# Stick-breaking attention: 1 - beta from a second sigmoid on ScalarE in place of VectorE's complement

## The chip, the cores and the metric

One NeuronCore of a Trainium2 chip runs the kernel. The metric is the device time of one execution, in microseconds, as the median over the runs. TensorE (PE), VectorE (DVE), ScalarE (ACT), GpSimd (POOL) and SyncE (SP) each work through a queue of their own in order and are tied together by semaphores. A wait `wait_ge(s, n)` holds everything behind it on that engine's queue.

## What is computed

The kernel is one layer of a decoder for 1024 prompt tokens and 8 samples of 8 new tokens each. The change concerns its mixer B, stick-breaking attention with 8 heads of 64. For a query q and the keys k ahead of it:

```python
z = q.k / 8 + bias[head]
beta = sigmoid(z)
a[k] = beta[k] * prod(1 - beta[k'] for k < k' < q)
o = sum(a[k] * v[k] for k < q)
```

The reference does the product as a sum of `log_sigmoid(-z)` and takes exponents at the end. The samples see 2048 cached keys in 16 pages each (through a page table) and their own new ones. The rest of the layer (projections, windowed attention, branch products, cross attention, the MLP) is left as it is.

## The kernel before

The program runs one stage after another: the input projections, the window attention, the stick-breaking stage (`stick_breaking` on TensorE, L1566), the branch products and merge with the stored gates, the output projection, the cross attention and the MLP.

**Two jobs in one loop.** The stick-breaking stage interleaves the prompt's attention with that of the samples. The prompt's work is 48 steps (`psteps`, L193): four head pairs j, and for each the query blocks i = 0 to 7 with their keys cut in rows of at most 512. The widths n of the twelve steps of a head pair are 128, 256, 384, 512, 128, 512, 256, 512, 384, 512, 512, 512; query blocks 4 to 7 take two steps each, the later keys first, and a row of the product buffer holds both. The samples' work is 16 page steps of 8 pages; three prompt steps go with one page step, and four page steps make a group of two samples. A page step's loop index is m, and t = 3m + r.

**TensorE's order in loop step t** (L1578 to L1599) is written out by hand: page scores for m when r = 0 (L1525), the scores of step t + 2 (`pair_scores`, L1453, with a mask at L1458), an early page transpose (`turn_page`, L1497; none when r = 0), the transposes of the weights of step t (`pair_turn`, L1470), a middle page transpose, the value products of step t - 1 (L1484), the sample's transposes (L1533, r = 2) or value products (L1553, r = 0), a late page transpose. All page transposes write one PSUM bank, KB: each waits until the copy of the page before it (`page_keys` on ScalarE, L1877, semaphore s_bktv) is done.

**ScalarE's order in loop step t** (L1924 to L1939): the two sigmoids of step t + 2 (`pair_sigmoid`, L1887, one per head of the pair), the early page copy, the copy of the turned weights (L1895), the middle page copy, the sample's sigmoid (L1906, r = 0) or copy (L1913, r = 2), the late page copy. The scores of a step wait until the sigmoids of the step before have read their two banks (s_bg).

**VectorE** (`pair_weights`, L2380) takes beta in `be`, writes 1 - beta into the row buffer `Qp` (`complement`, L2372), runs the product backwards over the keys with a scan per head (`remainder`, L2377), and multiplies beta with the row shifted by one key (L2392, semaphore s_ba). The samples' `new_weights` and `sample_weights` do the same for `beN` and `beS` with the rows `QN` and `QS`.

**Pages.** SyncE issues the loads of 128 key and 128 value pages in turn (L693 to L721), each with its page number read from the table first; key pages have 4 buffers, value pages 16.

**Behind the stage** VectorE merges the branch products with the gate rows (L2472 to L2483). POOL loads the gate rows into `sg`, two buffers in the region RH (L943 to L947); the first four loads are issued when the windows are done.

Of the kernel before, what the change touches and what calls it, by code (L numbers as in the profile page):

```python
# [11 lines left out]
ALU = mybir.AluOpType  # L12
# [3 lines left out]
P = 128  # L16
# [45 lines left out]
def hybrid_decoder_kernel(nc, ins, outs, scratch):  # L62
# [149 lines left out]

    def ended_before(t):

        return sum(1 for x in chain_ends if x < t)
# [14 lines left out]
    with ExitStack() as ctx:  # L230
        def sb(name, shape, dt=F32):
            return ctx.enter_context(nc.sbuf_tensor(name, shape, dt))

        def sem(name):
            return ctx.enter_context(nc.semaphore(name))
# [34 lines left out]
        sbr = sb("sbr", [P, 1])  # L270
        epsc = sb("epsc", [P, 1])
# [96 lines left out]
        Qp = cut(RX, 3072, 2, SEQ + 1)  # L368
# [158 lines left out]
        s_bq = sem("pair_complement_ready")  # L527
# [85 lines left out]
        def zbank(e):  # L613

            return bank(e)
# [168 lines left out]
        def _(gp):  # L784
# [39 lines left out]
            gp.wait_ge(s_small, 16 * 10)  # L824
            link(nc.gpsimd.memset(newmask[:, :], 0.0))
# [117 lines left out]
            for i in range(KT):  # L943
                if i >= 2:
                    gp.wait_ge(s_ml, i - 1)
                for j in range(2):
                    gp.dma_start(sg[:, i % 2, j, :], gate_rows[j, i]).then_inc(s_gl[i % 2], 16)  # L947
                if i == 2:
                    gp.dma_start(gain, norm_cross[0:1, :].to_broadcast([P, D])).then_inc(s_vgl, 16)
# [716 lines left out]
        def _(act):  # L1666
# [212 lines left out]
            def pair_sigmoid(t):  # L1879

                j, _, _, n = psteps[t]
                act.wait_ge(s_bS, t + 1)
                if t >= 3:
                    act.wait_ge(s_bt, t - 2)
                for e in range(2):
                    h = 2 * j + e
                    last = nc.scalar.activation(be[:, t % 3, e, 0:n], zbank(e)[:, 0:n], ACT.Sigmoid, bias=sbb[:, h:h + 1])  # L1887
                last.then_inc(s_bg, 1)
# [8 lines left out]
            def sample_sigmoid(k):  # L1897

                act.wait_ge(s_zq, k + 1)
                if k == 0:  # L1900
                    nc.scalar.activation(beN, bank(ZS)[:, 0:4 * NEWK].rearrange("p (g n) -> p g n", g=4), ACT.Sigmoid,
                                         bias=sbr[:, 0:1]).then_inc(s_zg, 1)
                    return
                if k >= 2:
                    act.wait_ge(s_zt, k)
                nc.scalar.activation(beS, bank(ZS)[:, :], ACT.Sigmoid, bias=sbr[:, 0:1]).then_inc(s_zg, 1)  # L1906
# [8 lines left out]
            nc.scalar.preload_act_table_set("sigmoid_and_others")  # L1915
            pair_sigmoid(0)
# [134 lines left out]
        def _(dve):  # L2051
# [319 lines left out]
            def complement(out, of):  # L2371
                return nc.vector.tensor_scalar(out, of, -1.0, 1.0, ALU.mult, ALU.add)  # L2372

# [6 lines left out]
            def pair_weights(t):  # L2380
# [6 lines left out]
                complement(Qp[:, :, at:at + n], be[:, t % 3, :, 0:n]).then_inc(s_bq, 1)  # L2387
                dve.wait_ge(s_bq, t + 1)
                for e in range(2):
                    remainder(Qp[:, e, at:at + n], n, Qp[:, e, at + n:at + n + 1]).then_inc(s_bR, 1)  # L2390
                dve.wait_ge(s_bR, 2 * (t + 1))
                nc.vector.tensor_tensor(be[:, t % 3, :, 0:n], be[:, t % 3, :, 0:n], Qp[:, :, at + 1:at + n + 1],  # L2392
                                        ALU.mult).then_inc(s_ba, 1)

            def new_weights():
                dve.wait_ge(s_zg, 1)
                complement(QN[:, :, 0:NEWK], beN).then_inc(s_zs, 1)
                dve.wait_ge(s_zs, 1)
# [6 lines left out]
            def sample_weights(m):  # L2405
# [6 lines left out]
                nc.vector.tensor_copy(row[:, 512:513], carry)  # L2412
                complement(row[:, 0:512], beS).then_inc(s_zs, 1)
                dve.wait_ge(s_zs, m + 2)
# [29 lines left out]
            nc.vector.memset(Qp[:, :, SEQ:SEQ + 1], 1.0)  # L2444
# [187 lines left out]
```

## Time and profile before

| | us |
|---|---|
| three runs: median (lowest to highest) | 2292.85 (2289.76 to 2295.64) |
| the profiled execution | 2290.4 |
| its span, first to last instruction | 2288.4 |
| TensorE busy in the span | 2103.5 (92%) |
| VectorE busy | 912.7 (40%) |
| ScalarE busy | 599.1 (26%) |
| POOL busy | 101.6 (4%) |

The mean granted clock of TensorE over the span is 0.974 of its full 2.4 GHz. The shares of the whole span are averages over stages with different limits, so a stage is read by its own stretch. In a row of waits, the engine and line that stood come first, then the line whose end released it, then the total, the count and the longest wait. In a row of the timeline, the start and the duration come first, then engine, line and operation, and in brackets the idle time before it with its releaser. RA, RQ and RO are regions of SBUF in which the tiles of this stage lie, so `be`, `Qp` and the pages all show as RA. The stick-breaking stage lies from 812 to 1126 us.

### The profile page before, as it was taken

The numbers are of one execution on the slowest core, as the hardware profiler recorded it, in microseconds if no ns is written. First come the engines' busy times: TensorE is split into PE (matmuls) and PEld (weight loads), VectorE is DVE, ScalarE is ACT, GpSimd is POOL, SyncE is SP. The second block draws the span as 40 slices with busy tenths as digits, with TensorE's granted clock in tenths as the row PEclk, the third lists the DMA queues.
The fourth block names the chain that finished last, engine by engine and source line by source line (L and its number), as shares of the span: only waits on it lengthen the run. The fifth ranks groups of instructions, "written<-read, shape, count | busy, mean of one in ns | idle before, by whom it ended". The sixth has DMA issues, their size and how long they took to land.

```text
span 2288.4 us, 32891 instructions
## 1 busy us (share of the span) xinstructions
PE 2103.5 (92%) x13864; PEld 1785.7 (78%) x13864; DVE 912.7 (40%) x1148; ACT 599.1 (26%) x953; POOL 101.6 (4%) x180
## 2 busy tenths in 40 slices
PE   6999999999986778888999996799999999999998
PEld 6999999999954655555667764498888888888886
DVE  6121111111116647776552315534443434444336
ACT  5311111111151145555310323421111111111113
POOL 3120011001020000000000000000000000000000
PEclk9999999999998889999999997999999999999999
DMA  6878773212284357777633031011111111111102
GB/s 212 268 235 272 232 258 102 57 50 67 82 303 172 139 177 228 224 229 227 192 143 115 19 110 56 1 47 37 56 38 56 37 38 37 48 45 55 38 19 78
DMA packets 146132, 274.63 MB, mean 120 GB/s; under 512 B 10921, under 2 KB 83394, under 8 KB 145218
## 3 DMA queue, kind: packets, MB, share of 16 engines
q1 hardware_dynamic: 129874, 181.50, 25.1%
q10 hardware_dynamic: 2656, 46.80, 6.1%
q0 software_dynamic: 13456, 44.23, 5.7%
q8 instruction: 110, 1.80, 0.3%
q14 instruction: 36, 0.29, 0.0%
HBM read 244.72 MB, written 73.77 MB: 139 GB/s over the span
## 4 chain that ended last, share of the span: by engine, by line
PE 80%; DVE 7%; ACT 5%; issue 3%; DMA 3%; SPq 2%; PEldq 0%; ACTq 0%; PEld 0%; DVEq 0%
PE psum L1659 14%; PE psum L996 13%; PE psum L1000 13%; PE psum L998 13%; PE psum L977 5%; PE psum L1497 2%; PE psum L1453 1%; PE psum L1346 1%; PE psum L1348 1%; PE psum L1347 1%; PE psum L1419 1%; PE psum L1525 1%; PE psum L1046 1%; PE psum L1484 1%; PE psum L1286 1%
## 5 line engine op out<-in xcount | busy, mean ns | idle before, releaser
L996 PE MATMUL psum<-h0H,w0H 128*128 128x368 f32 (+1 forms) x1080 | 239.0, 330 | 1.7 <-DVE w0L L2279 1.7
L1000 PE MATMUL psum<-h0H,w0L 128*128 128x368 f32 (+1 forms) x1080 | 237.1, 328 | 0.0
L998 PE MATMUL psum<-h0L,w0H 128*128 128x368 f32 (+1 forms) x1080 | 237.1, 328 | 0.0
L2592 DVE TENSOR_TENSOR xt<-psum,xt 128x1024 f32<-128x1024 f32 x144 | 174.6, 1221 | 138.4 <-PE psum L1659 138.4
L1659 PE MATMUL psum<-wH,hidH 128*128 128x512 f32 (+1 forms) x576 | 179.5, 393 | 11.4 <-DVE xt L2592 11.4
L996 PEld LDWEIGHTS psum<-h0H,w0H 128*128 128x128 f32 x1080 | 184.5, 188 | 2.0 <-DVE w0L L2279 2.0
L1000 PEld LDWEIGHTS psum<-h0H,w0L 128*128 128x128 f32 x1080 | 185.6, 188 | 0.0
L998 PEld LDWEIGHTS psum<-h0L,w0H 128*128 128x128 f32 x1080 | 185.6, 188 | 0.0
L1659 PE MATMUL psum<-wH,hidL 128*128 128x512 f32 (+1 forms) x576 | 177.8, 390 | 0.0
L1659 PE MATMUL psum<-wL,hidH 128*128 128x512 f32 (+1 forms) x576 | 177.4, 389 | 0.0
L2279 DVE TENSOR_TENSOR w0L<-RA,w0H 128x1024 fp32r<-128x1024 f32 x46 | 56.3, 1225 | 278.9 <-ACT w0H L1710 278.8
L1000 PE MATMUL psum<-hTH,wL 128*128 128x368 f32 x744 | 163.3, 328 | 0.0
L996 PE MATMUL psum<-hTH,wH 128*128 128x368 f32 x744 | 163.3, 328 | 0.0
L998 PE MATMUL psum<-hTL,wH 128*128 128x368 f32 x744 | 163.3, 328 | 0.0
L2583 DVE TENSOR_TENSOR PA<-PA 128x1088 f32<-128x1088 f32 x32 | 41.4, 1292 | 269.1 <-ACT PA L2037 269.1
L1979 ACT CAST wH<-PA 128x2048 fp32r<-128x2048 f32 x32 | 61.0, 1906 | 282.5 <-PE psum L1659 282.5
L1659 PEld LDWEIGHTS psum<-wH,hidH 128*128 128x128 f32 (+1 forms) x576 | 103.2, 182 | 40.7 <-DVE xt L2592 17.8
L996 PEld LDWEIGHTS psum<-hTH,wH 128*128 128x128 f32 x744 | 128.2, 188 | 2.0
L998 PEld LDWEIGHTS psum<-hTL,wH 128*128 128x128 f32 x744 | 127.9, 188 | 0.0
L1000 PEld LDWEIGHTS psum<-hTH,wL 128*128 128x128 f32 x744 | 127.9, 188 | 0.0
L1659 PEld LDWEIGHTS psum<-wL,hidH 128*128 128x128 f32 (+1 forms) x576 | 104.7, 182 | 26.6
L1659 PEld LDWEIGHTS psum<-wH,hidL 128*128 128x128 f32 (+1 forms) x576 | 104.7, 182 | 26.0
(300 smaller groups left out, 2879.8 us busy)
## 6 DMA issues: line engine op xcount, KB each, us to landing
RA<-in_cache_sb_k SPq DMA_DIRECT2D x128, 256.0 KB, 3.0
RA<-in_cache_sb_v SPq DMA_DIRECT2D x128, 256.0 KB, 3.0
RA<-in_w_in SPq DMA_DIRECT2D x46, 512.0 KB, 6.4
PA<-in_w_up SPq DMA_DIRECT2D x16, 1024.0 KB, 5.3
PA<-in_w_down SPq DMA_DIRECT2D x16, 1024.0 KB, 4.9
out<-in_cache_win_k ACTq DMA_DIRECT2D x8, 2040.0 KB, 9.3
out<-in_cache_win_v ACTq DMA_DIRECT2D x8, 2040.0 KB, 14.9
RA<-in_cache_win_k SPq DMA_DIRECT2D x26, 512.0 KB, 6.4
```

The costliest lines, as they stand in the source:

```text
L977: last = pe.matmul(out, w, rhs[:, k, a:b], start=(k == 0), stop=(k == len(lhs) - 1))
L996: pe.matmul(out, wh, rhs_high[:, k, a:b], start=(k == 0), stop=False)
L998: pe.matmul(out, wh, rhs_low[:, k, a:b], start=False, stop=False)
L1000: last = pe.matmul(out, wl, rhs_high[:, k, a:b], start=False, stop=(k == len(high) - 1))
L1046: last = pe.transpose(psum[:, at + k * P:at + k * P + n], src[0:n, k * P:(k + 1) * P], ident[0:n, 0:n])
L1286: last = pe.matmul(put(bank(4 + 2 * dst + y)[HD * e:HD * (e + 1), :]), v, pick(wU[pr][e][g]), start=first_here, stop=(g == 2 and tile == 7 ...
L1497: last = pe.transpose(bank(KB)[:, p * P:(p + 1) * P], kpg[:, n % KR, p * P:(p + 1) * P], ident[:, :])
L1659: last = pe.matmul(psum[0:n, at + 512 * b:at + 512 * b + 512], st[:, (c - 1) % 2, k, t * P:t * P + n], mv[:, k, 512 * b:512 * b + 512], st ...
L1979: nc.scalar.copy(wH[:, n % 2, :], raw[:, i % 2, :]).then_inc(s_wh, 1)
L2279: nc.vector.tensor_tensor(w0L[:, n % 2, :], w0[:, n % 2, :], w0H[:, n % 2, :].bitcast(F32), ALU.subtract).then_inc(s_wl, 1)
L2583: nc.vector.tensor_tensor(hid[:, :], hid[:, :], hid[:, :], ALU.mult).then_inc(s_hq, 1)
L2592: nc.vector.tensor_tensor(xt[0:n, t, :], psum[0:n, at:at + 1024], xt[0:n, t, :], ALU.add).then_inc(s_ev, 1)
```

## The change

VectorE's complement goes. ScalarE runs a second sigmoid on the negated score (scale -1, negated bias), from the same PSUM bank, straight into the product row. There are now two product rows for the prompt, used in turn by rows of `psteps`; the second one lies where the second buffer of gate rows will lie, so POOL loads that buffer only after the last prompt weights. A second sigmoid into a row waits until VectorE has finished the weights of the row before last. The samples are treated alike.

```diff
@@ -210,6 +210,12 @@
         _, i, lo, _ = psteps[t]
         return SEQ - P * (i + 1) + lo
 
+    row_of = [sum(1 for _, _, lo, _ in psteps[0:t] if lo == 0) for t in range(NP)]
+
+    def row_before_last_done(t):
+
+        return sum(1 for r in row_of if r <= row_of[t] - 2)
+
     def ended_before(t):
 
         return sum(1 for x in chain_ends if x < t)
@@ -268,6 +274,8 @@
         maskb = sb("maskb", [P, P], BF16)
         sbb = sb("sbb", [P, SBH])
         sbr = sb("sbr", [P, 1])
+        lessb = sb("lessb", [P, SBH])
+        lessr = sb("lessr", [P, 1])
         epsc = sb("epsc", [P, 1])
         ssq = sb("ssq", [P, len(rows)])
         rsd = sb("rsd", [P, len(rows)])
@@ -365,7 +373,7 @@
         vpg = [cut(RR, KR * SBW, 8, SBW)[:, n, :] for n in range(8)]
         vpg += [cut(RH, 4 * TOK, 8, SBW)[:, n, :] for n in range(8)]
         be = cut(RX, 0, 3, 2, 512)
-        Qp = cut(RX, 3072, 2, SEQ + 1)
+        Qp = [cut(RX, 3072, 2, SEQ + 1), cut(RH, 2 * TOK, 2, SEQ + 1)]
         ab = cut(RX, 5122, 2, 2, 512)
         abS = cut(RX, 7170, 512)
         aN = cut(RX, 7682, 512)
@@ -524,7 +532,6 @@
         s_nmk = sem("new_key_bias_ready")
         s_bS = sem("pair_scores_ready")
         s_bg = sem("pair_sigmoid_ready")
-        s_bq = sem("pair_complement_ready")
         s_bR = sem("pair_remainder_ready")
         s_ba = sem("pair_weights_ready")
         s_bt = sem("pair_weights_turned")
@@ -822,6 +829,8 @@
 
 
             gp.wait_ge(s_small, 16 * 10)
+            link(nc.gpsimd.tensor_scalar(lessb[:, :], sbb[:, :], -1.0, None, ALU.mult))
+            link(nc.gpsimd.tensor_scalar(lessr[:, :], sbr[:, :], -1.0, None, ALU.mult))
             link(nc.gpsimd.memset(newmask[:, :], 0.0))
             for group in range(4):
                 t = newmask[:, group * P:(group + 1) * P]
@@ -943,6 +952,8 @@
             for i in range(KT):
                 if i >= 2:
                     gp.wait_ge(s_ml, i - 1)
+                if i == 1:
+                    gp.wait_ge(s_ba, NP)
                 for j in range(2):
                     gp.dma_start(sg[:, i % 2, j, :], gate_rows[j, i]).then_inc(s_gl[i % 2], 16)
                 if i == 2:
@@ -1884,7 +1895,15 @@
                     act.wait_ge(s_bt, t - 2)
                 for e in range(2):
                     h = 2 * j + e
-                    last = nc.scalar.activation(be[:, t % 3, e, 0:n], zbank(e)[:, 0:n], ACT.Sigmoid, bias=sbb[:, h:h + 1])
+                    nc.scalar.activation(be[:, t % 3, e, 0:n], zbank(e)[:, 0:n], ACT.Sigmoid, bias=sbb[:, h:h + 1])
+                done = row_before_last_done(t)
+                if done:
+                    act.wait_ge(s_ba, done)
+                at = row_at_q(t)
+                for e in range(2):
+                    h = 2 * j + e
+                    last = nc.scalar.activation(Qp[row_of[t] % 2][:, e, at:at + n], zbank(e)[:, 0:n], ACT.Sigmoid,
+                                                bias=lessb[:, h:h + 1], scale=-1.0)
                 last.then_inc(s_bg, 1)
 
             def pair_turned(t):
@@ -1898,12 +1917,17 @@
 
                 act.wait_ge(s_zq, k + 1)
                 if k == 0:
-                    nc.scalar.activation(beN, bank(ZS)[:, 0:4 * NEWK].rearrange("p (g n) -> p g n", g=4), ACT.Sigmoid,
-                                         bias=sbr[:, 0:1]).then_inc(s_zg, 1)
+                    new = bank(ZS)[:, 0:4 * NEWK].rearrange("p (g n) -> p g n", g=4)
+                    nc.scalar.activation(beN, new, ACT.Sigmoid, bias=sbr[:, 0:1])
+                    nc.scalar.activation(QN[:, :, 0:NEWK], new, ACT.Sigmoid, bias=lessr[:, 0:1], scale=-1.0).then_inc(s_zg, 1)
                     return
                 if k >= 2:
                     act.wait_ge(s_zt, k)
-                nc.scalar.activation(beS, bank(ZS)[:, :], ACT.Sigmoid, bias=sbr[:, 0:1]).then_inc(s_zg, 1)
+                nc.scalar.activation(beS, bank(ZS)[:, :], ACT.Sigmoid, bias=sbr[:, 0:1])
+                if k >= 2:
+                    act.wait_ge(s_za, k)
+                nc.scalar.activation(QS[:, (k - 1) % 2, 0:512], bank(ZS)[:, :], ACT.Sigmoid, bias=lessr[:, 0:1],
+                                     scale=-1.0).then_inc(s_zg, 1)
 
             def sample_turned(k):
                 act.wait_ge(s_zt, k + 1)
@@ -1913,6 +1937,7 @@
                 nc.scalar.copy(dst, src).then_inc(s_ze, 1)
 
             nc.scalar.preload_act_table_set("sigmoid_and_others")
+            act.wait_ge(s_nmk, 4)
             pair_sigmoid(0)
             sample_sigmoid(0)
             pair_sigmoid(1)
@@ -2368,9 +2393,6 @@
             last.then_inc(s_qk, 1)
             tile_output(1)
             dve.wait_ge(s_out, 16 * V_ROW_STORES)
-            def complement(out, of):
-                return nc.vector.tensor_scalar(out, of, -1.0, 1.0, ALU.mult, ALU.add)
-
             def remainder(row, n, after):
 
                 keys = row[:, ::-1]
@@ -2384,18 +2406,15 @@
                 dve.wait_ge(s_bg, t + 1)
                 if t:
                     dve.wait_ge(s_ba, t)
-                complement(Qp[:, :, at:at + n], be[:, t % 3, :, 0:n]).then_inc(s_bq, 1)
-                dve.wait_ge(s_bq, t + 1)
+                row = Qp[row_of[t] % 2]
                 for e in range(2):
-                    remainder(Qp[:, e, at:at + n], n, Qp[:, e, at + n:at + n + 1]).then_inc(s_bR, 1)
+                    remainder(row[:, e, at:at + n], n, row[:, e, at + n:at + n + 1]).then_inc(s_bR, 1)
                 dve.wait_ge(s_bR, 2 * (t + 1))
-                nc.vector.tensor_tensor(be[:, t % 3, :, 0:n], be[:, t % 3, :, 0:n], Qp[:, :, at + 1:at + n + 1],
+                nc.vector.tensor_tensor(be[:, t % 3, :, 0:n], be[:, t % 3, :, 0:n], row[:, :, at + 1:at + n + 1],
                                         ALU.mult).then_inc(s_ba, 1)
 
             def new_weights():
                 dve.wait_ge(s_zg, 1)
-                complement(QN[:, :, 0:NEWK], beN).then_inc(s_zs, 1)
-                dve.wait_ge(s_zs, 1)
                 for group in range(4):
                     last = remainder(QN[:, group, 0:NEWK], NEWK, QN[:, group, NEWK:NEWK + 1])
                 last.then_inc(s_zR, 1)
@@ -2409,9 +2428,8 @@
                 dve.wait_ge(s_za, m + 1)
                 row = QS[:, m % 2, :]
                 carry = QN[:, group, 0:1] if g == 0 else QS[:, (m + 1) % 2, 0:1]
-                nc.vector.tensor_copy(row[:, 512:513], carry)
-                complement(row[:, 0:512], beS).then_inc(s_zs, 1)
-                dve.wait_ge(s_zs, m + 2)
+                nc.vector.tensor_copy(row[:, 512:513], carry).then_inc(s_zs, 1)
+                dve.wait_ge(s_zs, m + 1)
                 remainder(row[:, 0:512], 512, row[:, 512:513]).then_inc(s_zR, 1)
                 dve.wait_ge(s_zR, m + 2)
                 nc.vector.tensor_tensor(beS, beS, row[:, 1:513], ALU.mult).then_inc(s_za, 1)
@@ -2441,7 +2459,9 @@
                                                      o[HD * e:HD * (e + 1), :, at:at + NQ])
                 last.then_inc(s_zoe, 1)
 
-            nc.vector.memset(Qp[:, :, SEQ:SEQ + 1], 1.0)
+            dve.wait_ge(s_woe, 2)
+            for row in Qp:
+                nc.vector.memset(row[:, :, SEQ:SEQ + 1], 1.0)
             link(nc.vector.memset(QN[:, :, NEWK:NEWK + 1], 1.0))
             pair_weights(0)
             new_weights()
```

## Rows read from the trace of the kernel before

**Rows 1.** Busy time by stretch: us, PE, PEld, DVE, ACT, POOL, clock, DMA.

```profile
812.00:1126.00 314.00, 273.04 (x3116) 180.53 (x3117) 214.56 (x293) 175.63 (x308) 2.14 (x4) 0.97 0.74 222
...
1015.60:1089.60 74.00, 66.17 (x766) 44.01 (x768) 52.90 (x72) 42.97 (x76) 0.00 (x0) 1.00 0.77 229
```

**Rows 2.** Waits, 812 to 1126 us: total, times, longest.

```profile
DVE RA L2372 <- ACT RA L1887: 58.1, 21, 15.8
...
PE psum L1497 <- ACT RQ L1877: 22.7, 35, 1.3
...
PE psum L1525 <- ACT RQ L1877: 9.4, 13, 0.7
...
PE psum L1497 <- DMA RA<-in_cache_sb_k: 1.6, 3, 0.8
```

**Rows 3.** Groups by shape, 812 to 1126 us: busy, mean ns, idle before.

```profile
L1470 PE MATMUL psum<-ident,RA 128*128 128x128 f32 x288 | 39.9, 275 | 0.2 <-DVE RA L2392 0.2
...
L1887 ACT ACTIVATE RA<-psum,sbb 128x512 f32<-128x512 f32 x48 | 30.4, 684 | 35.4 <-PE psum L1453 29.8 <-PE psum L1458 5.5
...
L1906 ACT ACTIVATE RQ<-psum,sbr 128x512 f32<-128x512 f32 x16 | 11.6, 722 | 0.0
...
L1887 ACT ACTIVATE RA<-psum,sbb 128x256 f32<-128x256 f32 x16 | 6.7, 472 | 2.8 <-PE psum L1458 2.8
...
L1887 ACT ACTIVATE RA<-psum,sbb 128x128 f32<-128x128 f32 x16 | 5.0, 365 | 0.4
```

**Rows 4.** One group of three steps: timeline of a full-width second step.

```profile
1022.87 1.13 PE L1453 MATMUL psum<-RQ 64*128 64x512 f32 x4
...
1024.05 1.27 ACT L1887 ACTIVATE RA<-psum,sbb 128x512 f32<-128x512 f32 x2 [0.48 <-PE psum L1453]
...
1025.21 0.59 ACT L1877 COPY RQ<-psum 128x512 f32<-128x512 f32 x1
...
1025.67 1.04 ACT L1895 COPY RA<-psum 128x1024 f32<-128x1024 f32 x1
...
1025.94 0.63 PE L1497 MATMUL psum<-ident,RA 128*128 128x128 f32 x4 [0.47 <-ACT RQ L1877]
```

**Rows 5.** SyncE's queue: two K-page issues, one V page between them.

```profile
1028.81 0.34 SPq L696 DMA_DIRECT2D RA<-in_cache_sb_k  x1
...
1031.04 0.34 SPq L696 DMA_DIRECT2D RA<-in_cache_sb_k  x1
```

**Rows 6.** SyncE's own waits, 865 to 1126 us.

```profile
SPq L695 <- PE psum L1497: 5.7, 13, 1.3
```

**Rows 7.** Busy time of two lines alone, 812 to 1126 us (L1887, then L2372).

```profile
812.00:1126.00 314.00, 50.56 (x96) 0.97 0.74 222
...
812.00:1126.00 314.00, 33.84 (x65) 0.97 0.74 222
```

**Rows 8.** Timeline: ACT in a first and two narrow steps, one DVE product.

```profile
1042.13 1.22 DVE L2392 TENSOR_TENSOR RA<-RA 128x1024 f32<-128x1024 f32 x1
...
1042.34 0.59 ACT L1877 COPY RQ<-psum 128x512 f32<-128x512 f32 x1 [1.48 <-PE psum L1497]
...
1042.98 0.63 ACT L1887 ACTIVATE RA<-psum,sbb 128x128 f32<-128x128 f32 x2
...
1047.77 0.84 ACT L1887 ACTIVATE RA<-psum,sbb 128x256 f32<-128x256 f32 x2 [0.27 <-PE psum L1458]
```

**Rows 9.** Timeline at the handover: last product, second merge.

```profile
1116.12 1.23 DVE L2392 TENSOR_TENSOR RA<-RA 128x1024 f32<-128x1024 f32 x1
...
1141.72 1.35 DVE L2475 TENSOR_TENSOR RA<-psum,RA 128x736 f32<-128x736 f32 x2
```

**Rows 10.** Loads of the gate rows (L947): issue to landing.

```profile
DMA to landing us min/median/max: 3.7/4.6/6.5
```

**Rows 11.** Busy time and clock in two looser stretches, columns as in rows 1.

```profile
738.70:749.00 10.30, 5.38 (x26) 3.83 (x28) 7.53 (x14) 5.08 (x4) 0.00 (x0) 0.54 0.00 0
...
1414.60:1486.00 71.40, 53.64 (x302) 32.40 (x300) 45.41 (x50) 33.36 (x88) 0.00 (x0) 0.95 0.00 1
```

## The prediction

> **What bounds the kernel now.** The page's slices say where the change can act at all: every edited line runs in the stick-breaking stage, 812 to 1126 us of the span. So I read that stage alone. First its busy time: TensorE 273 us of 314, VectorE 215, ScalarE 176 [rows 1]. In one group of four page steps (74 us, twelve query steps) TensorE is busy 66.2 us, so 7.8 us are waiting. The question is for whom. The waits answer it: TensorE's transposes of key pages (L1497) stood 22.7 us for ScalarE's copy of the page before (L1877), the page scores (L1525) another 9.4 us for the same copy, and only 1.6 us for a page's transfer [rows 2]. The transposes of the weights (L1470), which are what VectorE feeds, waited 0.2 us in all [rows 3]. VectorE itself stood 58.1 us for ScalarE's sigmoid [rows 2]. So the pace is set by TensorE together with the copies that ScalarE makes between its own sigmoids; VectorE, busier than ScalarE, is off the path.
>
> The timeline of one step shows how. The scores of step t+2 end, ScalarE runs their two sigmoids (1.27 us), and only then copies the page that TensorE had transposed meanwhile (1025.21, 0.59 us); TensorE's next page transpose starts at 1025.94, after 0.47 us of waiting for that copy [rows 4]. There is one PSUM bank for page transposes, so TensorE can't go on without it. SyncE's queue is close behind: two K-page issues lie 2.23 us apart, with a V page between [rows 5], so 32 pairs cost 71.4 of the group's 74 us, and its queue waited for TensorE's page transposes just 5.7 us over the last 261 us [rows 6].
>
> **The change part by part.** *Removed:* VectorE's complement, 65 instructions, 33.8 us [rows 7], and the waits that ordered it. VectorE already waits for sigmoids, so inside the loop this is worth nothing; what hides it is ScalarE's sigmoid and the time until TensorE asks for the weights. Only at the stage's end, where VectorE's last chain is followed by nothing, it counts.
>
> *Added:* on ScalarE a second pair of sigmoids per step, between the first pair and the page copy, as long as the first: 50.6 us over 48 steps [rows 7], and one more per page step, 16 times 0.72 us [rows 3], with a small one for the new keys. ScalarE would be busy 176 + 51 + 12, some 239 us of 314: it isn't full. What counts is where the added time lies. The first pair of a 512-column step takes 1.27 us [rows 4] and one alone 0.684 [rows 3], so each further one adds 0.59 if it overlaps as the second does. The price of a second pair is therefore 1.17 us overlapped, 1.27 if the chain is broken between the pairs by the new wait. For 256 columns: 0.472 alone, 0.84 the pair [rows 3, 8], so 0.74 to 0.84. For 128: 0.365 and 0.63, so 0.53 to 0.63. I take the overlapped ends, since pair and page copy overlap too: the sigmoids start at 1024.05 and run to 1025.32, the copy starts at 1025.21 [rows 4].
>
> Steps come in threes. In the *first* of three no page is transposed between the scores and the weights; ScalarE idles there, at the least 1.48 us before its last page copy [rows 8] in a step with 512 columns. The added pair and the added page sigmoid are 1.17 + 0.62 = 1.79 us (0.722 less 0.1 of overlap), so 0.3 us spill over in that kind of step, three times: 0.9 us. In the others of the first kind I cost the addition at nothing; ScalarE's idle time hides it. In the *second and third* of three the added pair lies right between scores and page copy, where TensorE was already waiting. There are 30 such steps: the score steps 3 to 46 whose number isn't 2 modulo 3. By the list of widths they hold 16 of 512, 7 of 256 and 7 of 128 columns: 16 x 1.17 + 7 x 0.74 + 7 x 0.53 = 18.7 + 5.2 + 3.7 = 27.6 us. In some narrow ones TensorE hadn't waited (after the 128-column pair at 1042.98 [rows 8], say); I take 1.0 us off, an estimate between nothing and the 3.7 us of all 128-column steps.
>
> *At the start*, the pair before the first page copy is 256 columns wide: 0.7 us. *At the end* the last scores' pair (1.17) and the last page sigmoid (0.62) delay VectorE's last chain, less two complements at a mean of 33.8/65 = 0.52 us [rows 7]: +0.7, of which I take 0.5. *Given back:* with a slower TensorE pages come in time: -1.6 us [rows 2].
>
> *The new waits.* ScalarE's second pair waits until VectorE has finished the row before last; behind it stand the pair, the page copy and so TensorE's next page. In the row of the rows shown that is nearest, the 256-column step at 1047.77 needs the product that ended at 1043.35 [rows 8]: 4 us of cover, and without it each microsecond of lateness would go straight to TensorE. Cost: nothing. The scores of the next step wait for the later sigmoid, but TensorE is by then held by the page copy, which is later still. POOL's queue now waits for the last product before it loads the second pair of gate rows; behind it stand only loads that wait for merges anyway. The last product ends at 1117.35, the merge that reads those rows starts at 1141.72 [rows 9], and a load lands 3.7 to 6.5 us after issue [rows 10]: hidden, by some 15 us of branch products. The wait of ScalarE for the new-key mask and of VectorE for its own last window row, the two tiny negations on POOL in the first microseconds and the doubled row buffer: nothing, long done or idle engines.
>
> **Sum.** 27.6 + 0.9 - 1.0 + 0.7 + 0.5 - 1.6 = 27.1 us, say 27. The profiled execution took 2290.4 us (span 2288.4), 2.5 below the median of 2292.85 and inside its runs; with the change it would be 2317, and the median 2320 us, +1.2%. A measurement of this kernel can tell some 0.3% (7 us) from no change.
>
> Ends of my own case: low, only the sixteen 512-column steps count, less the page waits: 18.7 - 1.6 = 17, so 2310. High, nothing overlaps: 16 x 1.27 + 7 x 0.84 + 7 x 0.63 = 30.6, with 0.9, 1.7 at the start (0.53 and some 0.4 of the two sigmoids ahead of the 0.74 count too) and 1.17 + 0.62 = 1.8 at the end: 35, so 2328.
>
> **Rivals.** *VectorE sets the pace after all: faster.* Its place is the chain sigmoid, complement, running product, product. If TensorE's waits on page copies only mirror a late VectorE, 33.8 us less work there lets the stage run down to SyncE's queue, 71.4 against 74.0 us a group, four groups: -10.4 us, and about 1 at the end: 2281 us. It decides if VectorE's lateness exceeds the added sigmoid: the chain of a 512-column step loses less than the 1.17 us that it gains, so only a VectorE short of throughput can gain. For it: 215 us busy, more than ScalarE [rows 1]. Against it: 0.2 us of waiting at L1470 [rows 3], and 58.1 us in which VectorE waited for the sigmoid [rows 2]. Chance 0.05. The Trainium skill, page "Perfetto Trace Analysis", section "Identifying the Most-Contended Engine", judges VectorE and ScalarE by occupancy and TensorE by its weight loads rather than its matmuls, and would have the fullest engine relieved first. By that rule VectorE (215 us, against 181 of weight loads and 176 of ScalarE) is the engine to relieve and the change gains, down to this rival's 2281; the waits of this trace speak against it.
>
> *The page queue hides it: no change.* If SyncE's issue at 71.4 of 74.0 us a group is what paces TensorE, and the waits shown for ScalarE are only where TensorE happens to stand, later page copies fall into time that the pages need anyhow: 2293 us. For it: the queue is nearly solid [rows 5, 6]. Against it: TensorE waited for pages 1.6 us, for copies 22.7 + 9.4 [rows 2], and 27 us over some 4 groups is 7 us a group where the queue leaves 2.6. Chance 0.07.
>
> *The clock falls: slower still.* The stage runs at 1.00 with TensorE 89% busy [rows 1]. With 7 us more per group it would be 82% busy. In a stretch with 53.6 of 71.4 us busy (75%) the granted clock was 0.95, in a short one at 52% it was 0.54 [rows 11]; 1.00 is the 2.4 GHz level, and the mean falls as part of a stretch is granted 1.2 GHz. At 0.95 the 66.2 us become 69.7: 3.5 us more in four groups, +14: 2334 us. Against it: TensorE's longest waits would be some 2.5 us (1.3 [rows 2] and 1.17). Chance 0.08.
>
> **Numbers.** My case 0.80 (2310 to 2328), faster rival 0.05, no change 0.07, clock 0.08. Slower by over 0.3% is 0.80 + 0.08 = 0.88, within 0.3% 0.07, faster 0.05. The range runs from 2310 to 2332, which adds part of the clock's case.
>
> **What would show it.** Right: a group of four page steps takes 81 us instead of 74; TensorE's wait at L1497 for the page copy grows from 22.7 us towards 50, most of it in second and third steps with 512 columns; waits for pages vanish; SyncE's queue waits for TensorE some 7 us per group; VectorE drops to about 181 us busy and waits longer for sigmoids. Wrong: a group still at 74 us (the page queue), or shorter (VectorE); transposes L1470 waiting for the product; sigmoids waiting for VectorE; a granted clock below 1.00 in the middle of the stage; or any delay at the second merge.

## The result, and the profile after

The changed kernel takes 2327.32 us (median, 2324.72 to 2329.5) where the kernel before takes 2292.82 in the runs beside it: 34.5 us more, a ratio of 1.015 [1.0132, 1.0168]. Forecast were 2320 us and a ratio of 1.012. The profiled execution of the kernel after took 2325.83 us, its span 2324.0, which is 35.6 us longer than the span before. Between VectorE's last window product and the first branch product, the stick-breaking stage went from 312.35 to 345.25 us: +32.9. Ahead of the stage the span is 2.3 us shorter and behind it 5.0 longer. The 5.0 us are not the change's: in a second profile of the same kernel (e11 below) the stage took 345.25 us again and the part behind it 1164.58 us, where this profile has 1168.04 and the one before 1163.05. Single executions of e4, e5, e9, e12 and e13 below took 3087 to 9099 us; the medians there count them and the ratios leave them out, and without them these five medians are 0.2 to 0.7 us lower.

In the lines of after, the sigmoid of rows 3 is L1898 and the second sigmoid L1905 (L1929 for the samples). The page transposes are L1508, their copies L1888, the weights' transposes L1481, the page scores L1536, the scan L2399 and the product L2413. Over the whole span the engines' busy time (the page's first part) went up by 52.5 us on ScalarE and down by 31.6 on VectorE:

```profile
PE 2114.6 (91%) x13864; PEld 1791.6 (77%) x13864; DVE 881.1 (38%) x1084; ACT 651.6 (28%) x1066; POOL 103.3 (4%) x182
```

The busy time by stretch has the columns of [rows 1]: the whole stage, then its first two page steps, then the three groups of four page steps behind them.

```profile
812.00:1157.00 345.00, 281.77 (x3090) 185.94 (x3083) 181.71 (x225) 225.97 (x416) 1.16 (x3) 0.94 0.69 203
...
829.05:872.39 43.34, 34.51 (x291) 20.86 (x291) 21.60 (x25) 27.34 (x52) 0.00 (x0) 0.86 0.57 168
...
872.40:952.50 80.10, 66.03 (x762) 44.01 (x763) 44.96 (x56) 55.88 (x104) 0.00 (x0) 1.00 0.73 211
952.50:1034.70 82.20, 68.22 (x762) 45.75 (x762) 45.38 (x56) 56.08 (x104) 0.00 (x0) 0.97 0.72 208
1034.70:1117.80 83.10, 69.53 (x764) 45.85 (x765) 44.61 (x55) 55.88 (x104) 0.00 (x0) 0.95 0.70 202
```

VectorE does 33 us less, ScalarE 50 us more, and this stretch is 31 us longer than the 314 of [rows 1], whose ends lie a little differently in the stage. Compare the first group with the one of [rows 1]: the same clock, TensorE as busy (66.03 against 66.17), but 6.1 us longer. All of that is waiting. In the two groups behind it TensorE is busy 2 to 3.5 us more for the same instructions, at a lower granted clock. The first two page steps, here 43.34 us at 0.86, were 36.18 us long before, with TensorE busy 30.52 us at 0.95.

Whom TensorE waits for is in the waits of 812 to 1157 us, which answer to [rows 2] (total, times, longest):

```profile
DVE RA L2399 <- ACT RA L1905: 113.9, 35, 18.5
...
PE psum L1508 <- ACT RQ L1888: 49.1, 43, 2.2
...
ACT RQ L1888 <- PE psum L1508: 28.1, 43, 1.3
...
PE psum L1536 <- ACT RQ L1888: 9.3, 13, 0.7
```

and SyncE's own waits from 871 to 1157 us, the last fourteen page steps, to [rows 6]:

```profile
SPq L702 <- PE psum L1508: 30.8, 33, 3.0
```

TensorE's wait for the page copy went from 22.7 to 49.1 us, that at the page scores stayed (9.4, now 9.3), and waits for a page's transfer are gone. SyncE's queue, which ran nearly solid, now stands 30.8 us for TensorE in the last fourteen page steps (5.7 before). VectorE's relief turned into waiting for sigmoids: 58.1 us before, 113.9 now.

The groups by shape, 812 to 1157 us, answer to [rows 3] (busy, mean ns, idle before):

```profile
L1481 PE MATMUL psum<-ident,RA 128*128 128x128 f32 x288 | 41.1, 280 | 0.5 <-DVE RA L2413 0.5
...
L1905 ACT ACTIVATE RA<-psum,lessb 128x512 f32<-128x512 f32 x48 | 30.4, 692 | 0.0
L1898 ACT ACTIVATE RA<-psum,sbb 128x512 f32<-128x512 f32 x48 | 30.4, 683 | 36.2 <-PE psum L1464 29.8 <-PE psum L1469 6.4
```

TensorE hardly waits for VectorE's products (0.5 us at L1481), the second sigmoid costs what the first does, and it never waits: its idle time is 0.0. Its busy time alone, L1905 in the same stretch, answers to [rows 7]:

```profile
812.00:1157.00 345.00, 49.94 (x94) 0.94 0.69 203
```

One full-width second step shows the mechanism. This timeline answers to [rows 4]:

```profile
1125.09 1.13 PE L1464 MATMUL psum<-RQ 64*128 64x512 f32 x4
...
1126.26 1.26 ACT L1898 ACTIVATE RA<-psum,sbb 128x512 f32<-128x512 f32 x2 [0.48 <-PE psum L1464]
...
1127.42 1.27 ACT L1905 ACTIVATE RA<-psum,lessb 128x512 f32<-128x512 f32 x2
...
1128.56 0.60 ACT L1888 COPY RQ<-psum 128x512 f32<-128x512 f32 x1
...
1129.31 0.63 PE L1508 MATMUL psum<-ident,RA 128*128 128x128 f32 x4 [1.63 <-ACT RQ L1888]
```

The page copy starts 2.30 us after the first sigmoid, where it was 1.16 before, because the second pair stands ahead of it in ScalarE's queue. TensorE's wait at the next page transpose is 1.63 us where it was 0.47: +1.16, against the 1.17 of the prediction's overlapped pair.

At the end of the stage, VectorE's timeline answers to [rows 9]: from the start of the last product to the merge that reads the second gate buffer it is 25.3 us, and was 25.6. The later load of the gate rows delays nothing.

```profile
1147.07 1.23 DVE L2413 TENSOR_TENSOR RA<-RA 128x1024 f32<-128x1024 f32 x1
...
1172.34 1.35 DVE L2495 TENSOR_TENSOR RA<-psum,RA 128x736 f32<-128x736 f32 x2
```

### The profile page after: what moved, and what is told of

Its sections match the earlier page's. It is cut to its first block, busy times and chain, and to the rows that moved or that the text cites. A ratio compares the mean times of both kernels' runs of the same rounds, so it can differ in the third digit from the quotient of the medians.

```text
span 2324.0 us, 32944 instructions
## 1 busy us (share of the span) xinstructions
PE 2114.6 (91%) x13864; PEld 1791.6 (77%) x13864; DVE 881.1 (38%) x1084; ACT 651.6 (28%) x1066; POOL 103.3 (4%) x182
## 4 chain that ended last, share of the span: by engine, by line
PE 80%; DVE 7%; ACT 7%; issue 3%; DMA 2%; SPq 0%; PEldq 0%; ACTq 0%; PEld 0%; DVEq 0%
PE psum L1670 14%; PE psum L1007 13%; PE psum L1011 13%; PE psum L1009 13%; PE psum L988 5%; PE psum L1508 2%; PE psum L1464 2%; PE psum L1536 1%; PE psum L1357 1%; ACT RQ L1888 1%; PE psum L1359 1%; PE psum L1358 1%; PE psum L1495 1%; PE psum L1430 1%; ACT RA L1905 1%
## 5 line engine op out<-in xcount | busy, mean ns | idle before, releaser
L2399 DVE TENSOR_TENSOR_SCAN RA<-RA,zeroc 128x512 f32<-128x512 f32 (+3 forms) x96 | 92.4, 1004 | 114.0 <-ACT RA L1905 113.9
L1508 PE MATMUL psum<-ident,RA 128*128 128x128 f32 x512 | 85.7, 293 | 49.5 <-ACT RQ L1888 49.1
```

Source lines behind the costliest of these rows:

```text
L1508: last = pe.transpose(bank(KB)[:, p * P:(p + 1) * P], kpg[:, n % KR, p * P:(p + 1) * P], ident[:, :])
L2399: return nc.vector.tensor_tensor_scan(out=keys, data0=keys, data1=zeroc[:, 0:1].to_broadcast([P, n]), initial=after, op0=ALU.mult, op1=ALU ...
```

## The experiments

Medians in us; the ratio is to the kernel before on the same chip, with its 95% interval.

| run | what it is | median | ratio |
|---|---|---|---|
| the change | | 2327.32 | 1.015 [1.0132, 1.0168] |
| e1_pair_after_middle | second pair behind the middle page copy | 2297.38 | 1.0025 [1.0014, 1.0036] |
| e2_by_bank | e1, each score bank freed by itself | 2299.34 | 1.003 [1.002, 1.0041] |
| e3_neither | neither second pair nor complement | 2290.06 | 0.9995 [0.9984, 1.0005] |
| e4_complement_back | the change, and VectorE's complement as well | 2327.83 | 1.0155 [1.0135, 1.0175] |
| e5_first_only | second pair in first steps alone | 2295.21 | 1.0008 [0.9997, 1.0018] |
| e6_others_only | second pair in second and third steps alone | 2324.98 | 1.0141 [1.0125, 1.0157] |
| e8_filler | the change, idempotent transposes in TensorE's waits | 2320.77 | 1.0126 [1.011, 1.0142] |
| e11_changed_again | the change, beside e13 | 2325.85 | 1.0146 [1.0131, 1.016] |
| e13_filler_again | e8 once more | 2319.59 | 1.0114 [1.0094, 1.0133] |
| e9_scores_first | e1, scores ahead of page scores | 2290.32 | 0.9993 [0.9982, 1.0004] |
| e12_scores_first_by_bank | e9 with e2's edit | 2291.38 | 0.9989 [0.9977, 1.0001] |
| e10_before_scores_first | before, scores ahead of page scores | 2288.74 | 0.9983 [0.9969, 0.9997] |

### Place or amount of ScalarE's work: e1

```diff
                 for e in range(2):
                     h = 2 * j + e
                     nc.scalar.activation(be[:, t % 3, e, 0:n], ...)
+
+            def pair_negated(t):
...
                 if middle is not None:
                     page_keys(middle)
+                if t + 2 < NP:
+                    pair_negated(t + 2)
```

> The changed kernel with one thing moved: ScalarE issues the second pair of sigmoids of step t + 2 not right behind the first pair but behind the middle page copy of the loop step. Same instructions, same amount of work. If the loss comes from the pair's place ahead of the early page copy (my theory), the page copies are on time again and what is left is that the next scores wait for a bank: they could start 0.8 us after the middle copy and the pair takes 1.17, so some 0.4 us in each of the 16 full-width steps of the second and third kind, 6 to 8 us in all: 2298 to 2304 us. If the loss is the amount of ScalarE's work wherever it stands, 2325 to 2330 us, as the changed kernel. If most of it is VectorE getting its rows late, it gets worse: over 2330.

It measured 2297.38 us, just under the expected range: 30 of the 34.5 us are gone, with the same instructions on every engine. From the last window product to the first branch product its profile has 320.1 us, the changed kernel's 345.3 and the one before 312.4, so 25 of the stage's 33 us. Its timeline in a full-width second step (the second pair is L1909 here), then a line of its waits (805 to 1157 us) and of its busy time in one group:

```profile
1028.09 1.27 ACT L1898 ACTIVATE RA<-psum,sbb 128x512 f32<-128x512 f32 x2 [0.48 <-PE psum L1464]
...
1029.24 0.59 ACT L1888 COPY RQ<-psum 128x512 f32<-128x512 f32 x1
...
1029.97 0.63 PE L1508 MATMUL psum<-ident,RA 128*128 128x128 f32 x4 [0.47 <-ACT RQ L1888]
...
1031.12 1.28 ACT L1909 ACTIVATE RA<-psum,lessb 128x512 f32<-128x512 f32 x2
...
1032.45 1.13 PE L1464 MATMUL psum<-RQ 64*128 64x512 f32 x4 [0.45 <-ACT RA L1909]
```

```profile
PE psum L1508 <- ACT RQ L1888: 24.1, 39, 1.8
```

```profile
1019.60:1094.90 75.30, 65.94 (x762) 44.03 (x762) 45.08 (x56) 55.89 (x104) 0.00 (x0) 1.00 0.77 225
```

The page copy starts again 1.15 us after the first pair starts, TensorE's wait is back at 0.47, and most of the second pair's 1.28 us runs while TensorE transposes and multiplies. ScalarE is as busy per group as in the changed kernel (55.89 against 55.88 us) and the group takes 75.3 us instead of 80.1 or more. So the loss is the place in the queue, not the amount of work. In the steps a new wait of 0.45 us is left: the next scores stand for the second pair, which frees their banks late. It comes to 3.9 us in all, the page scores wait 12.2 us where they waited 9.4, and the start and the end of the stage are some 1.0 us longer each.

### The rest of e1's loss: e2

```diff
                 for e in range(2):
+                    if t:
+                        pe.wait_ge((s_bh, s_bg)[e], t)
...
-                last.then_inc(s_bg, 1)
+                    last.then_inc((s_bh, s_bg)[e], 1)
```

> As the run before, and each of the two sigmoids of the second pair frees its own bank with its own semaphore, so the first of the next step's two score products can start while the second sigmoid still reads. By my theory the 0.4 us per step go too: 2293 to 2299 us, as the kernel before the change. By the theory of ScalarE's amount of work still 2325 to 2330 us. If the scores' wait for the bank isn't what is left in the run before, both runs take the same.

A miss: 2299.34, no better than e1. The scores' wait for the bank is gone from the list, and the page steps are still as long as in e1 (19.31 and 19.32 us, 19.53 and 19.54). The place of the timeline above, here with the second pair at L1910 and the scores at L1465, shows why:

```profile
1030.67 1.28 ACT L1910 ACTIVATE RA<-psum,lessb 128x512 f32<-128x512 f32 x2
...
1031.48 1.64 PE L1465 MATMUL psum<-RQ 64*128 64x512 f32 x4
```

The first head's scores now start before the pair has ended, without a wait. But in e1 the products of the two heads overlapped and took 1.13 us together; pulled apart they take 1.64, and the second head's, which still need the second sigmoid, end no earlier: 1.17 us after the pair's end here (1033.12 and 1031.95), 1.18 in e1 (1033.58 and 1032.40). The 0.45 us moved from waiting into the products. The waits for the page copy stay where they were (24.0 us; L1509 is the page transpose here):

```profile
PE psum L1509 <- ACT RQ L1889: 24.0, 39, 1.8
```

### What VectorE's relief is worth: e3 and e4

e3 takes the complement away and puts nothing in its place: the scan reads beta itself instead of 1 - beta, so it multiplies other numbers in the same way. e4 keeps the second sigmoids and computes the complements on VectorE too.

```diff
 e3
-                    nc.scalar.activation(Qp[row_of[t] % 2][:, e, at:at + n], ..., scale=-1.0)
-                    remainder(row[:, e, at:at + n], n, row[:, e, at + n:at + n + 1])
+                    remainder(row[:, e, at:at + n], n, row[:, e, at + n:at + n + 1], be[:, t % 3, e, 0:n])
 e4
+                complement(row[:, :, at:at + n], be[:, t % 3, :, 0:n]).then_inc(s_bq, 1)
+                dve.wait_ge(s_bq, t + 1)
```

> The changed kernel without any second sigmoid, prompt and samples, and without the complement: VectorE's running products read beta in place of 1 - beta, so the numbers of the stick-breaking weights are others. This is the removal of VectorE's 65 complements alone. By my theory that is worth the end of the stage only: 2290 to 2293 us, and the transposes L1497 (L1508 after) wait for page copies some 23 us as before. If VectorE's load set the pace, 2278 to 2284 us.

> The changed kernel with VectorE's complements put back beside the second sigmoids (each writes the same row). This is the addition to ScalarE alone. By my theory VectorE's work is hidden: 2326 to 2330 us, at most 2 us over the changed kernel. If the relief of VectorE gave back part of the loss, over 2333.

e3 took 2290.06 us, 0.9995 [0.9984, 1.0005]: without the complement and without its price elsewhere, nothing that can be measured is gained in the whole time (the profiled stage is 0.8 us shorter). Its page transposes wait for the copy as long as before (22.7 us):

```profile
PE psum L1508 <- ACT RQ L1888: 22.7, 35, 1.3
```

e4 took 2327.83, as long as the change within the noise, and TensorE's transposes of the weights, which VectorE feeds, hardly wait (1.2 us, a line of its groups by shape):

```profile
L1482 PE MATMUL psum<-ident,RA 128*128 128x128 f32 x288 | 41.1, 280 | 1.2 <-DVE RA L2419 1.2
```

VectorE's 34 us are covered with or without the change. The Trainium skill, page "Perfetto Trace Analysis", section "Identifying the Most-Contended Engine", would have the engine with the highest occupancy optimized first, with TensorE judged by its weight loads and not by its matmuls; here that was VectorE, and in these two runs 34 us of its work made no difference to the time.

### Which steps pay: e5 and e6

```diff
 e5 (e6 with != and == exchanged)
+                if t % 3 == 2:
...
+                    nc.scalar.activation(Qp[row_of[t] % 2][:, e, at:at + n], ..., scale=-1.0)
...
+                if t % 3 != 2:
+                    complement(row[:, :, at:at + n], be[:, t % 3, :, 0:n])
```

> The second pair of sigmoids on ScalarE only for the score steps 2, 5, 8, ... (those issued in the first step of three, where no early page copy follows) and for the samples; the other prompt steps get VectorE's complement back. ScalarE keeps some 17 + 12 of the 62 us that the change adds. By the theory of place these lie in ScalarE's idle time but for 0.3 us in three steps: 2293 to 2297 us. By the theory of the amount of ScalarE's work, near half of the loss: 2306 to 2312 us.

> The complement of the run before it: the second pair on ScalarE for the score steps issued in the second and third step of three (and for steps 0 and 1 and the samples), VectorE's complement for steps 2, 5, 8, .... By the theory of place nearly the whole loss stays: 2323 to 2330 us. By the theory of amount, some 17/62 of it goes: 2316 to 2320 us.

ScalarE's order in a loop step begins with the sigmoids of step t + 2, so the steps that are 2 modulo 3 are those whose sigmoids run in a first step. There alone (with the samples' second sigmoid) the added pair costs 1.0008 [0.9997, 1.0018], nothing that can be told from no change. In the others alone it costs 1.0141 [1.0125, 1.0157], which can't be told from the whole loss. The line of the waits for the page copy, 812 to 1160 us, first of e5, then of e6:

```profile
PE psum L1509 <- ACT RQ L1889: 24.4, 38, 2.3
```

```profile
PE psum L1509 <- ACT RQ L1889: 47.3, 41, 2.2
```

### What the clock adds: e8, e11 and e13

Two page steps of the changed kernel hold the same instructions, the eleventh and the fifteenth, which have the same widths. The busy time shows the first 3.7 us of each, then the whole step; below them are the page scores with which each begins, in TensorE's timeline.

```profile
1034.70:1038.40 3.70, 3.69 (x18) 0.72 (x18) 0.00 (x0) 0.00 (x0) 0.00 (x0) 0.50 0.78 230
...
1117.80:1121.50 3.70, 3.70 (x30) 1.64 (x30) 0.38 (x1) 0.69 (x2) 0.00 (x0) 1.00 0.77 234
```

```profile
1034.70:1058.30 23.60, 19.08 (x191) 11.44 (x191) 12.29 (x12) 14.84 (x26) 0.00 (x0) 0.90 0.64 179
1117.80:1139.10 21.30, 16.79 (x191) 11.04 (x191) 12.68 (x13) 14.85 (x26) 0.00 (x0) 1.00 0.72 213
```

```profile
1034.71 3.64 PE L1536 MATMUL psum<-RQ,qbb 128*32 128x512 f32 x16 [0.68 <-ACT RQ L1888]
...
1117.79 1.92 PE L1536 MATMUL psum<-RQ,qbb 128*32 128x512 f32 x16 [0.71 <-ACT RQ L1888]
```

At a granted 0.50, the level of 1.2 GHz, the same sixteen products take 3.64 us instead of 1.92, and TensorE's added busy time in the step (2.29 us) is all that the step is longer (2.30). Such stretches are what separates the group of 83.1 us from that of 80.1. To price them, e8 repeats transposes of the weights, with the same result, in TensorE's longest waits (filler, work that changes no number):

```diff
+                if t % 3 and t + 2 < NP and psteps[t + 2][3] == 512:
+                    for e in range(2):
+                        for x in range(n // P):
+                            last = pe.transpose(bank(AT + e)[...], be[...], ident[:, :])
                 last.then_inc(s_bt, 1)
```

> The changed kernel in which TensorE does the transposes of the weights twice in those second and third steps whose scores are 512 wide, that is in the 1.6 to 2.2 us in which it waits for the page copy: the same data into the same bank, 0.4 to 1.0 us more work per step. It tells what the clock costs. The profile of the changed kernel shows some 24 us at the 1.2 GHz level beyond the start of the stage, and page steps in them 0.6 to 2.3 us longer, some 5 us in the groups and 4 in the first two page steps. If the clock holds with the filler and those 5 to 9 us were its price: 2318 to 2322 us, groups of 80 us throughout. If they weren't, 2326 to 2330 us; if the doubled transposes come in the way of the copies, more.

> The changed kernel itself, beside the next run on the same chip, so that the filler is compared with it directly: 2325 to 2330 us.

> The kernel with the filler (e8) a second time. If the clock costs the changed kernel 5 to 9 us and the filler takes most of that away: 2318 to 2323 us and below every run of the changed kernel beside it. If the difference seen in e8 was between chips: 2325 to 2330 us.

With work added, the kernel is faster: 2320.77 us (2316.62 to 2322.33) against 2327.32 (2324.72 to 2329.5). Once more side by side it was 2319.59 against 2325.85, so 6.5 and 6.3 us. The ratios' intervals overlap in each pair, but the difference came out twice with the same sign and size. The busy time of e8's three groups:

```profile
872.90:953.00 80.10, 68.88 (x788) 46.88 (x788) 44.97 (x56) 55.87 (x105) 0.00 (x0) 1.00 0.73 212
953.00:1033.80 80.80, 70.11 (x788) 48.10 (x788) 45.00 (x56) 55.90 (x105) 0.00 (x0) 0.98 0.72 207
1033.80:1113.90 80.10, 68.88 (x788) 46.87 (x788) 44.96 (x56) 55.88 (x105) 0.00 (x0) 1.00 0.72 213
```

TensorE does 2.85 us more per group and the group is still 80.1 us, as the full-clock group of the changed kernel: the transposes lie in its waits. Two groups of three ran at 1.00 where the change had one of three. The eleventh page step in full, first of the changed kernel's second profile (e11), then of e8:

```profile
1035.10:1058.70 23.60, 19.08 (x190) 11.43 (x190) 12.29 (x12) 14.86 (x26) 0.00 (x0) 0.90 0.62 187
...
1033.90:1055.20 21.30, 18.32 (x204) 12.57 (x204) 12.71 (x13) 14.85 (x26) 0.00 (x0) 1.00 0.75 217
```

The filler shortens only steps that had run at a lower clock: at 1.00 the four steps of a group take 21.31, 18.92, 19.37 and 20.51 us with it and without it. From the last window product to the first branch product both profiles of the changed kernel have 345.25 us and both of the filler 340.02. So 5 to 6 us of the loss are the clock's at the least. The filler doesn't take all of it away (one group is still 80.8 us, and the first two page steps 42.6 us against 43.3); the sum further below puts the clock at 9.2 of the stage's 32.9 us and the waits at most of the rest.

### What sets the pace after that: e9, e10 and e12

In e1 the page scores still stand for the page copy. These runs put the prompt's scores ahead of them on TensorE, so that the copy has time to end: e9 on e1, e12 on e2, e10 on the kernel before.

```diff
-                    if r == 0:
-                        sample_page_scores(m)
                     if t + 2 < NP:
                         pair_scores(t + 2)
+                    if r == 0:
+                        sample_page_scores(m)
```

> The second pair behind the middle page copy, as in the run e1, and on TensorE in the first step of three the prompt's scores ahead of the page scores. The page scores waited 0.73 us for the last page copy at the start of nearly every page step; the prompt's scores (0.5 to 1.1 us) need only the sigmoids and would fill that wait. If each wait goes, 16 x 0.73 = 11.7 us less than e1's 2297: 2284 to 2289 us, less than the kernel before. SyncE's queue allows 71.4 us a group against 75.3 - 2.9 = 72.4. If the page scores' 1.9 us then delay the weights' transposes and the page behind them, the wait only moves: 2295 to 2299 us.

> The run e9 (second pair behind the middle page copy, scores first) and the two banks of the scores freed one by one, as in e2. In e9 the scores still wait 5.3 us for the second pair. In e2 taking that wait away gave nothing, since the page copies stood next. If it is so here too: 2289 to 2292 us, as e9; if the wait was on the path: 2285 to 2288 us.

> The kernel before the change with one edit: in the first step of three TensorE does the prompt's scores ahead of the page scores. Its page scores waited 9.4 us in all for the last page copy (0.7 us at nearly every page step). In the run e9 that order took the group of four page steps from 75.3 to 73.2 us. If SyncE's queue (71.4 us a group) is the next limit: 74.0 to about 72 us a group, 8 us in all less, 2283 to 2287 us. If SyncE's queue with its small waits already sets the 74: 2290 to 2294 us.

e9 took 2290.32 us, 7 less than e1, with groups of 73.2, 73.5 and 73.2 us. That is 2.1 us a group under e1, where 2.9, the page scores' whole wait, was forecast: partly a miss. The wait is gone, and the one for the banks has grown from 3.9 to 5.4 us (groups by shape and waits of e9, 805 to 1130 us):

```profile
L1536 PE MATMUL psum<-RQ,qbb 128*32 128x512 f32 x256 | 31.5, 610 | 0.0
```

```profile
PE psum L1464 <- ACT RA L1909: 5.4, 13, 0.5
```

e12, which frees each bank by itself, gains nothing over e9 (2291.38), as e2 gained nothing over e1. e10 took 2288.74 us, 0.9983 [0.9969, 0.9997], between the two outcomes expected, and in its groups by shape (812 to 1126 us) the gain runs into the page queue, which the prediction had as close behind: TensorE now waits 9.1 us for pages, 1.6 before.

```profile
L1497 PE MATMUL psum<-ident,RA 128*128 128x128 f32 x512 | 83.3, 287 | 31.4 <-ACT RQ L1877 20.5 <-DMA RA<-in_cache_sb_k 9.1
...
L1525 PE MATMUL psum<-RQ,qbb 128*32 128x512 f32 x256 | 31.6, 611 | 0.0
```

So e10 has the lowest median of the study, by less than the intervals of e10 and e9 can tell apart, and e9 is the version that keeps the change and loses nothing that can be measured. A second PSUM bank for page transposes was not tried.

## Why the prediction was right

**The bound and the mechanism held.** TensorE with ScalarE's copies set the pace; the place was second and third steps with the pair between scores and page copy. The step shown gives +1.16 us where 1.17 was taken, e6 shows that those steps hold nearly the whole loss, e5 that the first ones hide it, and e1 that the same work elsewhere is nearly free.

**The complement was worth nothing**, as costed: e3 and e4.

**The waits and queues costed at nothing** were so: the second pair never waited for VectorE (0.0 us idle ahead of L1905), the second merge was not later, and pages came in time. Group length, the wait towards 50 us, SyncE's 7 us per group (30.8 - 5.7 over the fourteen page steps, or 3.5 groups, is 7.2) and VectorE's 181 us came as announced. ScalarE's busy time did not: 226 us where 239 were reckoned, since sigmoids and copies that follow one another overlap by some 0.1 us each and lines added one by one count that twice. Nothing hung on it. But a granted clock below 1.00, which was named as a sign of being wrong, came too.

**That the sum came near is in part luck: two errors of opposite sign.** The stage's pieces run between the starts of the page scores:

| term | predicted | measured |
|---|---|---|
| start of the stage | +0.7 | +1.0 (17.33 to 18.34) |
| page steps at full clock (27.6 + 0.9 - 1.0) | +27.5 | +23.9 |
| end of the stage | +0.5 | +0.1 |
| page waits given back | -1.6 | -1.3 |
| clock | 0 | +9.2 |
| the stage | +27.1 | +32.9 |

The full-clock part comes from the group of 80.1 us and one of 73.9 before. The four kinds of page step are longer by 1.16, 1.88, 2.30 and 0.86 us, 6.2 a group; the stage has the first two kinds, three groups and one more of the third kind: 3.04 + 18.6 + 2.30 = 23.9. Beside the list of widths this tells the terms apart. The added pairs that stand between scores and copies are 512 and 128 columns wide in the first kind, 256 and 512 in the second, 512 and 512 in the third, 128 and 256 in the last. So 512 columns cost 1.15 us and 256 cost 0.73, near the 1.17 and 0.74 taken, and 128 cost next to nothing (0.01 and 0.13, where 0.53 was taken): seven of them are the 3.7 us of which only 1.0 was taken off. The 0.9 us that were to spill over in first steps are not seen either. Both together are 3.6, the difference between 27.5 and 23.9.

The -1.3 is the first group before, which took 75.2 us for the others' 73.9. The clock's +9.2 is 5.1 in the second and third group (82.2 and 83.1 against 80.1) and 4.1 in the first two page steps, which grew by 7.2 us where their widths explain 3.0; TensorE's busy time there grew by the 4.0 us that fit. The filler gives back 5.2 of it in the profiled stage and 6.3 to 6.5 in the medians. Without the clock the stage would be 3.4 us under the 27.1 forecast; with it, it is 5.8 over.

**The step that failed** is the one that kept the clock apart as a rival, with chance 0.08 and +14 us on top. It came in part and together with the main case. The argument against it, that waits of 2.5 us are short, was no reason: the rows after show waits of at most 2.2 us and a granted 0.95 for a whole group. The other rivals fell. The faster one needed L1481 to wait for VectorE (0.5 us), and the page queue hid nothing: SyncE waited for TensorE, not the other way round.

## What to carry to other kernels

Work moved to an engine with time to spare is priced by where it stands in that engine's queue: ask which instruction lies right behind it and who waits for that one, since the same sigmoids cost 34 us ahead of a page copy and 4 behind it (33 and 8 in the profiled stage). Before relieving a busy engine, look for an engine that waits for it; here there was none, and 34 us of relief were worth nothing that the runs could tell. And a change that adds waiting to TensorE can cost both the wait and some clock, as it did here, so the two belong in one sum and not in two rival cases.

## What the runs showed of the hardware

In this case a TensorE whose waits lasted at most 2.2 us, and which was busy 66.03 of a group's 80.1 us, had stretches at a granted 0.50. They did not come in each such place: the same work with the same waits runs ahead of the page steps at 1034.7 and at 1117.8 us, and the first of them fell to 0.50 while the second stayed at 1.00. The busy time of the same 8.0 us of work ahead of each, up to where the first one fell:

```profile
1024.00:1032.00 8.00, 5.38 (x46) 3.77 (x47) 4.79 (x7) 5.95 (x12) 0.00 (x0) 1.00 0.74 220
...
1107.65:1115.65 8.00, 5.38 (x46) 3.77 (x46) 4.79 (x7) 5.95 (x12) 0.00 (x0) 1.00 0.70 217
```

In the second profile of the same kernel (e11) the same two steps took 23.60 and 21.32 us, so the difference came again. What decides between the two stays open. Useless transposes in those waits made the kernel some 6 us faster, twice.

The score products of two heads, which overlapped, took 1.13 us together; started apart, so that the first head's need not wait, they took 1.64 and ended no earlier (e2).
